# First norm reordered, table loads unchained, and half of the second batch's norm moved into FFN-in

## The diff under test

In the first batch, the adaLN weights are loaded and multiplied in quarters, the context tiles are loaded after the second of the four blocks, and `grow` (the norm gains for the tables) gets a key of its own and is loaded later. The norm's group function is split into load, square (with Ln and Exp) and scale; context is normalised, transposed and projected before the first latent group is squared, and each chunk's items have a new order. The two halves of a table are loaded without a wait between them. In FFN-in of the first half the loads for the output projection are woven in, and the transposes are spread wider. The second batch's context and its first 1024 tokens are normalised and transposed within FFN-in of the first batch's second half, the rest within FFN-out.

```diff
--- before.py
+++ after.py
@@ -379,6 +379,7 @@
     ident_bf = sb("ident_bf", [128, 128], BF16)
     up_bf = sb("up_bf", [64, 512], BF16)
     small_k = Tk("small")
+    grow_k = Tk("grow")
     modT = sb("modT", [128, 16, 3])
     modT_k = Tk("modT")
     mod2T = sb("mod2T", [128, 16, 3])
@@ -418,14 +419,23 @@
     ones_f, ones_k, off = AB.new(off, [128, 4], F32, "ones")
     up, up_k, off = AB.new(off, [64, 512], F32, "up")
     ident = cst[:, 0, :]
-    wa_items = [A.new(o, [128, KT, 512], F32, "wa%d_" % x)[0:2] for x, (A, o) in enumerate(((AH, 0), (AH, 4096), (AA, 8192), (AA, 12288)))]
+    wa_items = [A.new(o, [128, KT, 512], F32, "wa%d_" % x, ntk=4)[0:2] for x, (A, o) in enumerate(((AH, 0), (AH, 4096), (AA, 8192), (AA, 12288)))]
     S.dma("sp", cT, cT_d, owner=cT_k, writes=[cT_k])
     S.dma("sp", bada, bada_d[:, 0:2 * D], owner=bada_k, writes=[bada_k])
+    xr0, _ = AA.ring(0, 8, [128, D], F32, "xr")
+    xn0, xn0_off = AB.ring(0, 12, [128, D], BF16, "xn")
+
+    def load_ctx0():
+        for i in range(2):
+            ap, tk = xr0.next()
+            S.dma("sp", ap, ctx_d[0, i * 128:(i + 1) * 128, :], owner=tk, writes=[tk])
     for n in range(4):
-        S.dma("sp", wa_items[n][0], wada_d[:, :, n * 512:(n + 1) * 512], owner=wa_items[n][1], writes=[wa_items[n][1]])
-        if n == 0:
+        for p in range(4):
+            S.dma("sp", wa_items[n][0][:, 2 * p:2 * p + 2, :], wada_d[:, 2 * p:2 * p + 2, n * 512:(n + 1) * 512], owner=wa_items[n][1][p], writes=[wa_items[n][1][p]])
+        if n == 1:
+            load_ctx0()
             S.dma("sp", cst, cst_d, owner=cst_k, writes=[cst_k])
-            for dst, src in ((low, low_d), (grow, grow_d), (gn, gn_d), (lr1, lr1_d), (n1g, n1g_d), (n2g, n2g_d)):
+            for dst, src in ((low, low_d), (gn, gn_d), (lr1, lr1_d), (n1g, n1g_d), (n2g, n2g_d)):
                 S.dma("sp", dst, src, owner=small_k, writes=[])
             S.dma("sp", up, up_d, owner=up_k, writes=[up_k])
     small_k.w = (small_k.dsem, small_k.dcnt)
@@ -439,11 +449,14 @@
         wa, wa_k = wa_items[n]
         ps, ps_k = banks[n]
 
-        def mm(e, wa=wa, ps=ps, n=n):
-            for kt in range(KT):
-                e.matmul(ps[0:3, :], lhsT=scT[:, kt, :], rhs=wa[:, kt, :], start=(kt == 0), stop=False)
-            return e.matmul(ps[0:3, :], lhsT=ones_f[0:1, 0:3], rhs=bada[0:1, n * 512:(n + 1) * 512], start=False, stop=True)
-        S.op("pe", mm, reads=[scT_k, wa_k, bada_k, ones_k], writes=[ps_k])
+        for p in range(4):
+            def mm(e, wa=wa, ps=ps, n=n, p=p):
+                for kt in (2 * p, 2 * p + 1):
+                    last = e.matmul(ps[0:3, :], lhsT=scT[:, kt, :], rhs=wa[:, kt, :], start=(kt == 0), stop=False)
+                if p == 3:
+                    last = e.matmul(ps[0:3, :], lhsT=ones_f[0:1, 0:3], rhs=bada[0:1, n * 512:(n + 1) * 512], start=False, stop=True)
+                return last
+            S.op("pe", mm, reads=[scT_k, wa_k[p], bada_k, ones_k], writes=[ps_k])
         S.op("dve", lambda e, ps=ps, n=n: e.tensor_copy(out=mod_sb[:, n * 512:(n + 1) * 512], in_=ps[0:3, :]),
              reads=[ps_k], writes=[mod_k])
     ps, ps_k = banks[4]
@@ -470,16 +483,21 @@
         return pre.pop(key) if key in pre else loader()
 
     def norm_stages(load_tile, ntiles, dstT, dst_keys, sc_col, sh_col, xr_ring, xn_ring, stat_ring, bank_ring, act_kts=(0, 4), mk=modT_k):
-        def stage_n(g):
+        st_ = {}
+
+        def st_load(g):
             tiles = list(range(g * 4, min(ntiles, g * 4 + 4)))
-            nt = len(tiles)
             xrs = []
             for i in tiles:
                 xr, xr_k = xr_ring.next()
                 load_tile(i, xr, xr_k)
                 xrs.append((xr, xr_k))
-            stt, stt_k = stat_ring.next()
-            xns = [xn_ring.next() for _ in tiles]
+            st_[g] = [xrs, stat_ring.next(), None]
+
+        def st_sq(g):
+            xrs, (stt, stt_k), _ = st_[g]
+            nt = len(xrs)
+            xns = st_[g][2] = [xn_ring.next() for _ in xrs]
             for j, (xr, xr_k) in enumerate(xrs):
                 xn, xn_k = xns[j]
                 S.op("act", lambda e, xr=xr, xn=xn, j=j: e.activation(out=xn, in_=xr, func=AF.Square, accum_out=stt[:, j:j + 1]),
@@ -488,11 +506,20 @@
                  reads=[stt_k], writes=[stt_k])
             S.op("act", lambda e: e.activation(out=stt[:, 8:8 + nt], in_=stt[:, 4:4 + nt], func=AF.Exp, scale=-0.5),
                  reads=[stt_k], writes=[stt_k])
+
+        def st_sc(g):
+            xrs, (stt, stt_k), xns = st_[g]
             for j, (xr, xr_k) in enumerate(xrs):
                 xn, xn_k = xns[j]
                 S.op("dve", lambda e, xn=xn, xr=xr, j=j: e.tensor_scalar(out=xn, in0=xr, scalar1=stt[:, 8 + j:9 + j], scalar2=None, op0=ALU.mult),
                      reads=[xr_k, stt_k], writes=[xn_k])
             return xns
+
+        def stage_n(g):
+            st_load(g)
+            st_sq(g)
+            return st_sc(g)
+        stage_n.parts = (st_load, st_sq, st_sc)
 
         def stage_t(g, xns, kts=range(KT)):
             nt = len(xns)
@@ -532,8 +559,8 @@
             side[j][0]()
             j += 1
 
-    def norm1(b, xr_ring, xn_ring, stat_ring, bank_ring):
-        nc_n, nc_t = norm_stages(lambda i, ap, tk: S.dma("sp", ap, ctx_d[b, i * 128:(i + 1) * 128, :], owner=tk, writes=[tk]),
+    def norm1(b, xr_ring, xn_ring, stat_ring, bank_ring, ctx_loaded=False):
+        nc_n, nc_t = norm_stages(lambda i, ap, tk: None if ctx_loaded else S.dma("sp", ap, ctx_d[b, i * 128:(i + 1) * 128, :], owner=tk, writes=[tk]),
                                  2, hcT, [hcT_k], lambda kt: sc1e[:, kt, 2:3], lambda kt: sh1T[:, kt, 2:3],
                                  xr_ring, xn_ring, stat_ring, bank_ring, act_kts=(0, 4))
         nx_n, nx_t = norm_stages(lambda i, ap, tk: S.dma("sp", ap, x_d[b, i * 128:(i + 1) * 128, :], owner=tk, writes=[tk]),
@@ -571,10 +598,9 @@
         rr["u"] = Ring(banks[6:8])
 
         if b == 0:
-            xr_ring, _ = AA.ring(0, 8, [128, D], F32, "xr")
-            xn_ring, off = AB.ring(0, 8, [128, D], BF16, "xn")
-            stat_ring, _ = AB.ring(off, 3, [128, 12], F32, "stat")
-            nc_n, nc_t, nx_n, nx_t = norm1(b, xr_ring, xn_ring, stat_ring, RProxy())
+            xr0.i = 0
+            stat_ring, _ = AB.ring(xn0_off, 5, [128, 12], F32, "stat")
+            nc_n, nc_t, nx_n, nx_t = norm1(b, xr0, xn0, stat_ring, RProxy(), ctx_loaded=True)
 
         def new_set(A, off, s_):
             class HeadSet:
@@ -740,21 +766,26 @@
             b_ = [(lambda: bdec(*nxt), 0.5)] if nxt else []
             if h == 0 and c < 3 and b > 0:
                 z_ = [(lambda: lowrank(c + 1), 1.8)] + z_
-                pre_ = []
             elif h == 0 and c < 3:
                 def tpart(kts):
                     return lambda: nx_t(c + 1, nstate[c + 1], kts)
 
-                def nnext():
+                def nsq():
                     if c + 2 <= 3:
-                        nstate[c + 2] = nx_n(c + 2)
-                z_ = [(tpart(range(4, 8)), 1.2), (nnext, 0.0), (lambda: lowrank(c + 1), 1.8)] + z_
-                pre_ = [(tpart(range(0, 4)), 1.2)]
-            else:
-                pre_ = []
+                        nx_n.parts[1](c + 2)
+
+                def nsc():
+                    if c + 2 <= 3:
+                        nstate[c + 2] = nx_n.parts[2](c + 2)
+                    if c + 4 <= 3:
+                        nx_n.parts[0](c + 4)
+                pre_ = [(tpart(range(0, 4)), 1.2), (tpart(range(4, 8)), 1.2), (nsq, 0.0)]
+                if c >= 0:
+                    return [(qproj, 1.75)] + pre_ + [(kproj, 1.75), (lambda: lowrank(c + 1), 1.8), (gvproj(0), 1.9)] + z_ + [(gvproj(2), 1.9), (nsc, 0.0)] + b_ + [(ktrans, 0.5), (amat, 1.0)]
+                return pre_ + [(kproj, 0.9), (lambda: lowrank(c + 1), 1.8), (gvproj(0), 1.9)] + z_ + [(nsc, 0.0), (ktrans, 0.3)] + b_
             if c >= 0:
-                return [(qproj, 1.75)] + pre_ + z_ + [(kproj, 1.75), (gvproj(0), 1.9)] + b_ + [(gvproj(2), 1.9), (ktrans, 0.5), (amat, 1.0)]
-            return pre_ + z_ + [(kproj, 0.9), (gvproj(0), 1.9)] + b_ + [(ktrans, 0.3)]
+                return [(qproj, 1.75)] + z_ + [(kproj, 1.75), (gvproj(0), 1.9)] + b_ + [(gvproj(2), 1.9), (ktrans, 0.5), (amat, 1.0)]
+            return z_ + [(kproj, 0.9), (gvproj(0), 1.9)] + b_ + [(ktrans, 0.3)]
 
         F_order = [0, 1] + list(range(2, 17))
         B_order = [1, 0] + list(range(17, 2, -1))
@@ -852,13 +883,14 @@
             for _ in range(2):
                 tab, tab_k = ftab_r.next()
                 S.dma("sp", tab[:, 0], cs_d[:, 4 * c:4 * c + 4, :], owner=tab_k, writes=[tab_k])
-                S.dma("sp", tab[:, 1], ssa_d[:, 4 * c:4 * c + 4, :], owner=tab_k, writes=[tab_k])
+                S.dma("sp", tab[:, 1], ssa_d[:, 4 * c:4 * c + 4, :], owner=tab_k, writes=[])
+                tab_k.w = (tab_k.dsem, tab_k.dcnt)
 
         def fold_tab(c, which):
```

(86 more changed lines are left out.)

## The program it belongs to

```python
D_MODEL = 1024; BATCH = 16; SEQ = 2048; CTX_LEN = 256

def rms_norm(x, g):
    x32 = x.astype(jnp.float32)
    y = x32 * lax.rsqrt(jnp.mean(x32 * x32, axis=-1, keepdims=True) + EPS)
    return y.astype(x.dtype) * g

def modulate(h, shift, scale):
    return h * (1 + scale) + shift
...
        sh1, sc1, g1, sh2, sc2, g2 = [m[:, None, :] for m in adaln(c, w_ada[l], b_ada[l])]
        sh1c, sc1c, g1c, sh2c, sc2c, g2c = adaln(c_ctx, w_ada[l], b_ada[l])
        hc = modulate(rms_norm(ctx, norm1_g[l]), sh1c, sc1c)
        aq_c, ak_c, av_c, gq_c, gk_c, gv_c, gg_c, glr_c, mg_c = split_in(hc @ w_in[l])
...
        hx = modulate(rms_norm(x, norm1_g[l]), sh1, sc1)
        aq, ak, av, gq, gk, gv, gg, glr, mg = split_in(hx @ w_in[l])
...
        x = x + g1 * branch_merge(attn_x, gla_x, gg, mg, gla_norm_g[l], w_attn_proj[l], w_gla_proj[l], w_out[l])
        x = x + g2 * swiglu(modulate(rms_norm(x, norm2_g[l]), sh2, sc2), w_ffn_in[l], w_ffn_out[l])
```

## Where the time went without the edit

| | |
|---|---|
| Time, median of 3 runs | 3152.47 us (3151.55 to 3381.12) |
| The profiled execution: time, span | 3153.29 us, 3152.0 us |
| Spans of the eight cores | 3130.6 to 3152.0 us |
| TensorE matmuls busy | 2941.8 us (93%) |
| ScalarE, VectorE, GpSimd busy | 1382.7, 1249.7, 407.6 us |
| DMA, mean over the span | 80 GB/s |

### Its profile

The page is one execution under the profiler, slowest core; times in us unless marked ns, Lnnn a source line. Parts: engine busy times, 40 slices in busy tenths (PEclk is TensorE's granted clock), DMA queues, the critical chain, the costliest instruction groups (busy, mean ns, idle before and its releaser), DMA issues.

```text
span 3152.0 us, 54975 instructions; the slowest of 8 cores (3130.6 to 3152.0 us)
## 1 busy us (share of the span) xinstructions
PE 2941.8 (93%) x19248; PEld 1585.7 (50%) x19248; DVE 1249.7 (40%) x2306; ACT 1382.7 (44%) x2434; POOL 407.6 (13%) x739
## 2 busy tenths in 40 slices
PE   5799887999999999999998888799999999999999
PEld 1455544666544444444445664466654444444444
DVE  1444564444233433222243667444433343322222
ACT  1443557888721232301133656788872123230110
POOL 0211231000011111101100223100001111110110
PEclk8799999999999999999999999999999999999999
DMA  8633120010235657735551012000023555773542
GB/s 216 184 81 108 41 61 21 11 26 8 35 54 96 132 101 149 137 96 111 79 172 41 15 28 61 21 13 23 9 35 55 102 125 107 155 128 104 83 68 94
DMA packets 119322, 250.93 MB, mean 80 GB/s; under 512 B 10682, under 2 KB 31437, under 8 KB 118797
## 3 DMA queue, kind: packets, MB, share of 16 engines
q0 software_dynamic: 67024, 131.23, 25.3%
q1 hardware_dynamic: 52030, 116.19, 11.5%
HBM read 324.06 MB, written 37.75 MB: 115 GB/s over the span
## 4 chain that ended last, share of the span: by engine, by line
PE 81%; ACT 7%; DVE 4%; issue 4%; DMA 2%; SPq 1%; POOL 1%; DVEq 0%; ACTq 0%; POOLq 0%
PE ps L1590 10%; PE ps L1532 9%; PE ps L1525 9%; PE ps L1229 7%; PE ps L1372 7%; PE ps L1379 7%; PE ps L1213 6%; PE ps L699 4%; PE ps L1433 4%; PE ps L1347 4%; PE ps L670 3%; PE ps L1013 3%; ACT sb_arenaB L1220 3%; PE ps L895 2%; SPq L178 1%
## 5 line engine op out<-in xcount | busy, mean ns | idle before, releaser
L1220 ACT ACTIVATE sb_arenaB<-ps 128x1024 bf16<-128x1024 f32 x576 | 567.4, 1023 | 70.4 <-PE ps L1213 62.7
L1229 PEld LDWEIGHTS ps<-sb_arenaB 128*128 128x128 bf16 x4608 | 300.2, 97 | 154.3 <-issue 46.4
L1229 PE MATMUL ps<-sb_arenaB 128*128 128x129 bf16 x4608 | 353.7, 219 | 16.2 <-ACT sb_arenaB L1220 13.3
L1536 ACT ACTIVATE sb_arenaB<-ps 128x512 f32<-128x512 f32 x176 | 104.6, 595 | 564.8 <-PE ps L1525 564.1
L1532 PE MATMUL ps<-sb_hxT,sb_wbuf 128*128 128x512 bf16 x1408 | 333.9, 380 | 3.3 <-DMA sb_wbuf<-wfi 3.3
L1525 PE MATMUL ps<-sb_hxT,sb_wbuf 128*128 128x512 bf16 x1408 | 333.0, 379 | 0.0
L1590 PE MATMUL ps<-sb_arenaB,sb_arenaA 128*128 128x512 bf16 x1408 | 311.3, 383 | 0.0
L1537 DVE TENSOR_TENSOR sb_arenaA<-ps,sb_arenaB 128x512 bf16<-128x512 f32 x176 | 121.5, 692 | 454.1 <-PE ps L1532 451.4
L1213 PE MATMUL ps<-sb_arenaB 128*128 128x512 bf16 x1008 | 298.9, 379 | 0.2
L1379 PE MATMUL ps<-sb_arenaA,sb_wbuf 128*128 128x512 bf16 x1024 | 241.9, 379 | 0.0
L1372 PE MATMUL ps<-sb_hxT,sb_wbuf 128*128 128x512 bf16 x1024 | 241.9, 379 | 0.0
(11 more groups left out here) (226 smaller groups left out, 3851.2 us busy)
## 6 DMA issues: line engine op xcount, KB each, us to landing
sb_wbuf<-wfi POOLq DMA_DIRECT2D x176, 256.0 KB, 4.5
sb_wbuf<-wb POOLq DMA_DIRECT2D x104, 256.0 KB, 4.0
sb_arenaA<-x SPq DMA_DIRECT2D x48, 512.0 KB, 8.4
out<-sb_arenaA SPq DMA_DIRECT2D x32, 512.0 KB, 3.5
sb_arenaA<-out SPq DMA_DIRECT2D x32, 512.0 KB, 3.9
out<-sb_arenaA POOLq DMA_DIRECT2D x32, 512.0 KB, 4.4
sb_arenaB<-wfo POOLq DMA_DIRECT2D x22, 512.0 KB, 7.9
sb_arenaA<-w_ada SPq DMA_DIRECT2D x8, 1024.0 KB, 6.7
```

The lines of the kernel that those rows point to most:

```text
L1220: S.op("act", lambda e: e.activation(out=PT, in_=pS, func=AF.Exp, scale=ATT_SCALE, bias=-ATT_SHIFT), reads=pS_ks, writes=[PT_k])
L1229: last = e.matmul(oAll[:, sub, 0:129], lhsT=PT[:, x, sub * 128:(sub + 1) * 128], rhs=Vt[:, j, g, 0:129], start=(j == 0 and sub % 2 == 0), ...
```

## Measured

New time over old: 0.9883, so faster.

| | before | after |
|---|---|---|
| Median time | 3152.59 us | 3119.0 us (5 runs, 3111.73 to 3456.14) |
| Ratio after to before | | 0.9883, 95% interval 0.9861 to 0.9905 |
| Profiled execution: time, span | 3153.29, 3152.0 us | 3115.23, 3114.2 us |
| Spans of the eight cores, median | 3141.4 us | 3103.6 us |
| TensorE matmuls busy, slowest core | 2941.8 us | 2921.0 us |

A forecast was written before the change was run, and what follows sets the result against it. The prediction took TensorE to bound most of the span, with gains only where it waits; 10 + 8 + 9 + 1 = 28 us off gave 3124 us, range 3106 to 3141.

The forecast's parts named there:

- The start: Kernel opening: context first, quartered adaLN weights and a moved table row cut the 24.1 us latent-load wait by 10 us.
- The first head's chunks: At 60 to 140 us: earlier squares, loads two groups ahead and unwaited table loads fill TensorE idle time, 8 us with clock.
- The seam: Between the batches: starting the second batch's norm within FFN-in removes nearly all TensorE idle time, 9 us with the clock.
- The other side: FFN-in: squares awaiting loads delay SiLU evictions, stalling TensorE 5 to 10 us in each of four groups; 3160 us.
- The softer interleave: In the other FFN-in half, the softer interleave was to give 1 us.

The follow-up runs named there:

- the opening's part of the change alone: The kernel before with only the diff's changes up to the first head's chunks and the table loads; FFN, merge and batch boundary as before: 3132.7 and 3131.9 us.
- the seam's part alone: The kernel before with only the second batch's norm moved into FFN-in of the first batch's second half, and the norm's function split: 3144.5 us, ratio 0.9969.

## Review

### Why the prediction was right in size, and wrong in its terms

The forecast was 3124 us from a sum of 28 us; measured were 3119.0 us and, by the ratio, 37 us. The main cause of the outcome is the opening, 18 to 20 us: with the opening's part of the change alone the kernel took 3132 us, and the merge of the first batch started 19.6 us earlier. Within it the new order of items in the first head's chunks weighs most: with the old order put back alone the stretch to the second part of adaLN was 17 us longer. Then comes the seam between the batches with 9.0 us, and the interleave of the output projection with 8.6 us.

**The start, taken as 10 us, because ScalarE squares latent tiles ahead of the context's evictions.** The low-rank product of the context does start 12.2 us earlier, but 7.3 us of that are not kept, and that order was not what counted. With the squares put back ahead of the context's transposes, and all else changed, that product came 7.3 us later, but the second part of adaLN came at 151.9 us as against 151.6, and the kernel took 3115.0 us, the same as the change: what TensorE then loses at the context (two waits of 4.7 and 2.3 us) it saves at the norm's first four latent tiles, where it had waited 7.0 us. The chain before had 24.1 us on the latent load, but it named only the last of two arrivals: on the slowest core the modulation was ready at 61.6 us and the latent squares ended at 66 us, so all but a few microseconds was covered. What moved was the modulation, from 59.5 to 50.7 us in the median of the cores: with the adaLN weights loaded in whole blocks again, it came at 64.5 us, the low-rank product was back at 70.3 us, and the merge started 8.5 us later. The prediction named the quarters too, but as a helper and not as the cause.

**The first head's chunks, taken as 8 us.** Measured from the context's low-rank product to the second part of adaLN: 104.5 us before, 94.6 after, so 9.9 us. But this stretch took over the 7.3 us that the start handed on, so the chunks gained some 17 us and the start kept some 5. Two runs fit that split: with the squares put back the start was 4.9 us earlier than before and the end unchanged, and with the old order of items the end was 4.9 us earlier than before. So the first term was about half as large as taken and the second twice as large, and it is partly luck that their sum of 18 us came so near. The means were named only in part. The squares stood ahead of the key projection before as well. What held TensorE up was the eviction of the low-rank product, queued on VectorE behind four scalings that waited for four squares (12.8 us of waits before, 0.7 after). Loading two groups ahead was not tried alone. The wait between the table halves, put back alone, brought the second part of adaLN 10.8 us later, though by the adaLN weights, which are issued behind the tables, it had cost the kernel before nothing: there the sync engine issued them at 141 to 150 us and TensorE came for them at 173.7. The three don't add (17.2, 10.8 and the 9.3 us of the quarters would make 37 us, and the opening gained 22), because two paths meet there: TensorE's through the chunks and the sync engine's through tables and stores to the adaLN weights. Either one, put back, sets the end: with the table wait TensorE waits 22.9 us for those weights on the slowest core, with the old order it doesn't wait for them at all. Of the 22.1 us at that point 19.8 were left at the merge; where the other 2 us went was not followed.

**The seam, taken as 9 us, because TensorE idled 3.3 and 4.4 us at the start of FFN-out, on the second batch's tokens.** Measured 9.0 us, with the whole change and with the seam's part alone. The two idle stretches are gone, and where the granted clock had been 0.83 it is 1.00. FFN-in grew by 6.3 us, an estimated 4.4 of them the transposes that moved; FFN-out shrank by 15.3.

**The other side: squares that wait for tokens hold up the SiLU evictions in FFN-in, and TensorE stalls 5 to 10 us in each of four groups of token tiles.** It happens once in earnest and on one core: there TensorE waits 2.8 us in all for SiLU evictions, the longest 2.4 us, and on the seven others 0.5 to 0.6 us. The loads of a group stand in the program some units ahead of ScalarE's squares, so most of their time is covered: the chain has 12.72 us for such a load, during which TensorE has FFN-in's products.

**The softer interleave, taken as 1 us in FFN-in.** This is the term that made 28 out of 37. FFN-in's first half took 185.6 us before and after. But the same function is woven into the merge of both batches, and there its transposes, all evicted by ScalarE from two banks, had kept TensorE waiting: with this part alone each merge took 253.3 us in place of 257.4 to 257.7, 8.5 us for both. The cost by which the transposes are spaced changed in the diff from 0.4 to 1.0, and it acts wherever the function is woven in; the prediction followed only one of the two places.

### What to carry to other kernels

A wait in the chain names the last arrival; before it is counted as a gain, look up when the next-to-last one came, for only the difference can go. An earlier start of a stage is no gain until a later landmark has kept it. In an engine's queue a short eviction that TensorE needs belongs ahead of the bulk work of the next group, and the bulk work is best cut into parts (load, square, scale) that can be placed one by one. A small queue of dependent loads and stores, here two tables for each chunk, delays whatever is issued behind it, and its price shows only at the first transfer that is needed from there; and a changed interleave cost has to be followed to every list that it is woven into.

### What the runs showed that was not expected

- One wait between the halves of a 512 KB table, eight times over, moved the issue of the adaLN weights behind them from 139 to 145 us to 152 to 157 us over the cores, and TensorE on the slowest core then waited 22.9 us where it had waited 5.9.
- With the modulation early, a 128 KB load of low-rank weights, queued behind larger weights, took 19.8 us to land and became the wait before the first low-rank product (4.0 us of idle TensorE on the slowest core, at most 1.9 us on the others). Moving it ahead was not tried.
- The granted clock in 100 to 120 and 120 to 140 us went from 0.74 in both, with TensorE busy 15.05 and 14.07 us, to 1.00 with 17.27 and 18.52 us busy; with the old item order it was 0.78 and 0.70 with 14.93 and 11.67 us busy. So the 17 us of the item order hold both idle time and clock; no run tells them apart.
- Between key and value projection and the end of attention in batch 2, kernels that are identical there took 423.7 to 427.8 us. A difference of 3 us in the whole time says little about a change; the stage's own length does.
